# Where 144 modulation sums sit on VectorE: eight more per layer among the latent heads, four fewer in the early merge, three fewer in the feed-forward

### Which function is being tuned?

```python
# first block, per layer l
o_a, o_b, o_c, o_d = diff_attention, gated linear attention, latent attention, window attention
gates = sigmoid(gate_logits)                       # 4 x 1024 columns
merged = sum_n (branches[n] @ w_branch[l, n]) * gates[n]
h = h + rms_norm(merged @ w_out[l])
h = h + rms_norm(conv_ffn(rms_norm(h), ffn_w_up[l], ..., ffn_w_down[l]))   # D_FF = 2816, 22 tiles

# second block
cond = silu(c)
for i in range(2):
    mod = cond @ ada_w[i] + ada_b[i]               # 9 * 1024 numbers: 72 tiles of 128 per layer
    ...                                            # feed-forward, mixer, feed-forward, all modulated by mod
```

### What does the change do?

The latent heads take two sums at each of their eight places in a layer instead of one, the first four merge tiles one instead of two, and the feed-forward's up projection takes its first at j = 9 instead of j = 3, so three fewer (those at j = 3, 5, 7). Per layer that is 8 more, 4 fewer and 3 fewer, 73 instead of 72; the tiles run out inside the last layer's down projection, which takes 12 instead of 14. Nothing else is changed, and no sum is added or left out.

```diff
-        ADA = {"head": 2, "mla": 1, "merge": 4, "early": 2}
+        ADA = {"head": 2, "mla": 2, "merge": 4, "early": 1}
...
                     hidden(j)
-                    if j % 2:
+                    if j % 2 and j > 8:
                         ada(1)
...
                     hidden(cv_sb[:, 2 * (j % 2), :], fs, j, "hid", l, j)
-                    if j % 2 and j > 2:
+                    if j % 2 and j > 8:
                         ada(1)
```

### Where does the old version spend its time?

The page is one execution under the profiler, slowest core; times in us unless marked ns, Lnnn a source line. Parts: engine busy times, 40 slices in busy tenths (PEclk is TensorE's granted clock), DMA queues, the critical chain, the costliest instruction groups (busy, mean ns, idle before and its releaser), DMA issues.

```text
span 2383.8 us, 41243 instructions
## 1 busy us (share of the span) xinstructions
PE 2260.5 (95%) x16564; PEld 2092.4 (88%) x16564; DVE 1460.7 (61%) x2612; ACT 1083.6 (45%) x1996; POOL 771.9 (32%) x727
## 2 busy tenths in 40 slices
PE   7999999899999999999899999999999999888998
PEld 6878679889987778699799899988999999888998
DVE  5865447588777764476798664476644644436543
ACT  5554332455446453413655544424544544445443
POOL 3431102126534631122265244214342242131441
PEclk9999899999999998999999999999999999999999
DMA  7763248546775742477467655644556556533554
GB/s 233 203 189 106 92 164 300 195 141 215 247 238 158 206 141 80 140 278 253 141 216 239 223 172 183 186 133 135 166 186 179 176 186 183 165 126 131 186 180 131
DMA packets 121949, 429.33 MB, mean 180 GB/s; under 512 B 14959, under 2 KB 16927, under 8 KB 121632
## 3 DMA queue, kind: packets, MB, share of 16 engines
q1 hardware_dynamic: 94208, 333.80, 43.3%
q0 software_dynamic: 27408, 91.77, 13.3%
q10 hardware_dynamic: 144, 1.13, 0.1%
HBM read 425.55 MB, written 1.10 MB: 179 GB/s over the span
## 4 chain that ended last, share of the span: by engine, by line
PE 84%; DVE 8%; ACT 5%; issue 2%; POOL 1%; DMA 0%; SPq 0%; DVEq 0%; ACTq 0%
PE bank L386 21%; PE bank L388 20%; PE bank L387 20%; PE bank L751 5%; PE bank L376 3%; PE bank L474 2%; DVE ring_lo L1647 2%; ACT ring_hi L927 1%; PE bank L451 1%; PE bank L466 1%; PE bank L568 1%; DVE u L1635 1%; PE bank L610 1%; PE bank L611 1%; DVE cv_sb L1635 1%
## 5 line engine op out<-in xcount | busy, mean ns | idle before, releaser
L1647 DVE TENSOR_TENSOR ring_lo<-ring,ring_hi 128x1024 fp32r<-128x1024 f32 (+1 forms) x448 | 604.0, 1349 | 516.1 <-ACT ring_hi L927 515.6
L386 PE MATMUL bank<-x_hi,ring_hi 128*128 128x256 f32 (+2 forms) x3008 | 874.9, 291 | 24.7 <-POOL ring_lo L2411 6.0
L387 PE MATMUL bank<-x_lo,ring_hi 128*128 128x256 f32 (+2 forms) x3008 | 864.0, 287 | 0.0
L388 PE MATMUL bank<-x_hi,ring_lo 128*128 128x256 f32 (+2 forms) x3008 | 863.1, 287 | 0.0
L927 ACT ACTIVATE ring_hi<-ring 128x1024 fp32r<-128x1024 f32 (+1 forms) x550 | 566.8, 1034 | 322.9 <-PE bank L388 238.6
L386 PEld LDWEIGHTS bank<-x_hi,ring_hi 128*128 128x128 f32 x3008 | 577.1, 192 | 44.1 <-issue 23.1
L388 PEld LDWEIGHTS bank<-x_hi,ring_lo 128*128 128x128 f32 x3008 | 577.9, 192 | 0.0
L387 PEld LDWEIGHTS bank<-x_lo,ring_hi 128*128 128x128 f32 x3008 | 576.2, 192 | 0.5
L2411 POOL TENSOR_TENSOR ring_lo<-ring,ring_hi 128x1024 fp32r<-128x1024 f32 (+1 forms) x144 | 367.6, 2553 | 590.9 <-ACT ring_hi L927 324.5
L388 PE MATMUL bank<-hid_hi,ring_lo 128*128 128x256 f32 (+1 forms) x1056 | 299.3, 283 | 0.0
L386 PE MATMUL bank<-hid_hi,ring_hi 128*128 128x256 f32 (+1 forms) x1056 | 298.2, 282 | 0.0
(11 more groups left out here) (317 smaller groups left out, 2884.2 us busy)
## 6 DMA issues: line engine op xcount, KB each, us to landing
ring<-in_w_gu SPq DMA_DIRECT2D x192, 512.0 KB, 3.5
ada_ring<-in_ada POOLq DMA_DIRECT2D x144, 512.0 KB, 5.0
ring<-in_w_in SPq DMA_DIRECT2D x136, 512.0 KB, 4.5
ring<-in_ffn_up SPq DMA_DIRECT2D x104, 512.0 KB, 3.5
ring<-in_w_down SPq DMA_DIRECT2D x64, 512.0 KB, 3.5
ring<-in_w_branch SPq DMA_DIRECT2D x32, 512.0 KB, 4.0
ring<-in_ffn_down SPq DMA_DIRECT2D x32, 512.0 KB, 4.8
ring<-in_w_down SPq DMA_DIRECT2D x32, 384.0 KB, 3.3
```

The source lines that it names most:

```text
L386: pe.matmul(b[:, cs], ring_hi[:, i_hi, c0], x1, start=first and k == 0, stop=False)
L387: pe.matmul(b[:, cs], ring_hi[:, i_hi, c0], x2, start=False, stop=False)
L388: m = pe.matmul(b[:, cs], ring_lo[:, i, c0], x1, start=False, stop=last and k == nk - 1)
L1647: dve.tensor_tensor(ring_lo[:, i, 0:cols], ring[:, i, 0:cols], ring_hi[:, n % HIGH, 0:cols].bitcast(f32), ALU.subtract).then_inc(split(n)[ ...
```

### How long did it take before?

| | us |
|---|---|
| median of 3 runs | 2385.72 |
| lowest, highest | 2380.94, 2386.41 |
| the profiled execution's own time | 2385.57 |
| its span in the profile | 2383.8 |
| TensorE matmul busy | 2260.5 (95%) |
| VectorE busy | 1460.7 (61%) |
| ScalarE busy | 1083.6 (45%) |
| GpSimd busy | 771.9 (32%) |
| modulation sums (line 1666), 144 tiles | 171.6 |

### What happened to the run time?

About level: a run takes 0.36% less time than it did.

| | before | after |
|---|---|---|
| median, us | 2386.02 (7 runs) | 2376.36 (7 runs) |
| lowest, highest | 2380.94, 2387.50 | 2374.81, 2380.57 |
| ratio to before, 95% interval | | 0.9964 [0.9954, 0.9974] |
| span of the profiled execution | 2383.8 | 2375.2 |
| its mean granted TensorE clock | 0.972 | 0.977 |

The change made the kernel faster by 0.36%. Timed again beside other runs of the kernel before, the same changed kernel took 2377.28 us against 2383.56 us, ratio 0.9976 [0.9965, 0.9987]. The gain is clear of the noise in both comparisons; by the two ratios it is 6 to 9 us.

A forecast was written before the change was run, and what follows sets the result against it. TensorE, 95% busy, was taken to bound the kernel. 2385.7 - 1.1 (load issue) + 1.6 (last latent head) - 0.5 (VectorE's relief) = 2385.7, rounded down to 2385.0 us for the clock; range 2379 to 2390.

The forecast's parts named there:

- the last term: Whole kernel: 2385.7 us rounded down to 2385.0 for a clock that may fall less after shorter waits.
- The load issue ahead of GpSimd's cut: Feed-forward up projection: without the 0.52 us load issue, cut and TensorE's restart come 0.54 us sooner per layer, 1.1 us.
- VectorE's relief: Feed-forward: three sums of 1.2 us fewer per layer give at most 1.9 us per layer; 0.5 us counted in all.
- the one of 1.9 us: Feed-forward: largest TensorE wait on VectorE thought left behind the removed sums, the cap on the gain per layer.
- The early merge: Early merge: four sums fewer per layer gain nothing, because TensorE runs on without waits there.
- The last latent head: Last latent head: a second 1.2 us sum delays the reciprocal by about 0.8 us per layer, 1.6 us lost in two.
- The first three heads: First three latent heads: VectorE has slack, since TensorE has the next head's projections before it wants the scaled scores.
- Late tile loads in the latent heads: Latent heads: late loads delay VectorE and cuts about 1 us at 16 places, 2393 us; slower by over 0.3% got 0.06.

The follow-up runs named there:

- 29 copies: Changed kernel plus 29 overwritten copies of one product in tile 10 of the second block's first feed-forward, 3.5 us of TensorE work: 2379.78 us.

### Why was the prediction wrong?

It said 2385.0 us, range 2379 to 2390, and 0.88 for no change beyond 0.3%. Measured: 2376.36 us against 2386.02, ratio 0.9964 [0.9954, 0.9974]; timed again 0.9976 [0.9965, 0.9987].

**Main cause.** Moving the sum at j = 3 out of each layer's up projection makes the kernel faster; with that one sum per layer moved alone it took 2378.19 us against 2384.38. Of these 6 us only about 1.8 are a shorter wait of TensorE (3.1 to 2.2 us in layer 1, 2.9 to 2.0 in layer 0). The larger part, an estimated 3 to 4.5 us, is TensorE's granted clock: mean 0.9756 over 8 runs against 0.9737 over 29, at 1.7 us for 0.001 (how runs of one kernel differ) or 2.4 us (if TensorE set the time throughout). It is higher in stretches that the change doesn't touch, where the same work, coming a little earlier, meets fewer falls to 1.2 GHz at the pauses between stages. The firmest piece lies between the end of layer 0 and the top of layer 1: from about 690 to 770 us, with nothing moved there, the stretch takes 80.0 us in all five profiles without the sum at j = 3 and 82.1 to 82.2 in all three with it. The direct effects and this piece make 1.8 + 2.1 = 3.9 of the 6 us; where the rest falls differs between executions. That the amount of TensorE's work does not by itself set the time was seen by adding work to the changed kernel behind all that was changed: 1.9 us more work took it from 2377.28 to 2383.00 us, 3.5 us more work only to 2379.78. The first cost more than its length, the second did not; that the second kernel is also the faster of the two is likely, but their intervals against the kernel before overlap.

**The step that failed** was the last term: that the clock was worth rounding 2385.7 down to 2385.0. The trace before had it in view, a granted clock of 0.88 in 690 to 760 us and 0.94 in 1545 to 1700 us; after, 0.93 and 0.99. The runs put it at an estimated 3 to 4.5 us, not 0.7, and 2.2 us of that stand in the one stretch from 690 to 770 us. The prediction priced only places where instructions were moved, and carried any shift to the end of the kernel one for one.

**The load issue ahead of GpSimd's cut** (said: 0.54 us per layer). Right in mechanism, too small: 0.9 us. Missed was that the sum also ran beside GpSimd's cast of the hidden tile, which took 1.33 us with it and 0.41 without; 0.6 us of it was given back by a slower cut (3.35 instead of 2.75 us). The Trainium skill, GPSIMD Engine Reference, section 1 (Specifications), says that GpSimd shares its SBUF interfaces with VectorE, with contention against VectorE instructions that have two SBUF inputs, which the sum has. By that rule the cast should stretch beside the sum, and the trace agrees: 1.33 us beside it and 0.41 without.

**VectorE's relief** (said: at most 1.9 us per layer, 0.5 in all). Nothing of it is seen: TensorE's waits on VectorE's cuts stay at 2.8 us in 1160 to 1240 us in both kernels. Both of them, the one of 1.9 us too, end before 1186 us, ahead of the removed sum. The prediction took that one to lie behind it; behind it there was none to win.

**The early merge** (said: nothing). Right: with the latent and merge parts alone, TensorE was busy 90.00 of 90 us in 340 to 430 us as before.

**The last latent head** (said: 0.8 us lost per layer). Right in kind, 0.5 us: TensorE still had other matmuls to do for a part of the delay. The first three heads lost nothing, as said: from one ScalarE instruction near 779 us to the last head's first exponential near 1005 us it took 225.3 us before and 225.2 after. With latent and merge parts alone the kernel was slower, 2386.55 against 2384.38 us, ratio 1.0013 [1.0004, 1.0023]; 1.0 us of that is this wait; the rest fits the lower clock (mean 0.9728 against 0.9737).

**Late tile loads in the latent heads** (said: the strongest way to a slower kernel, 2393). Not seen: VectorE's idle time ahead of the 144 sums went down, from 8.3 to 5.1 us.

**The range** was too narrow for the kernel at hand. The kernel before itself ran from 2377.46 us (clock 0.976) to 2388.50 (0.972); anything that shifts all later work can move the median by several us, and here it went to 2376.36, below the fastest of those 29.

What stays open: why the clock falls behind one pause and not behind another was not worked out, and how the falls divide over the later boundaries differs between executions of one kernel. The changed kernel's two profiles agree in 690 to 760 us, with 0.93 and 0.94, but have 0.99 and 0.97 in 1545 to 1700 us. With 12 more products in the kernel before, 1.4 us of work, a gain of 3.5 us was expected from the clock; it took 2386.58 us against 2384.38, so the clock's falls could be explained but not forecast. The sums at j = 5 and 7 were not moved alone.

### What carries over to other kernels?

When a TensorE-bound kernel pauses at many stage boundaries, look at the granted clock of each stretch before and after, untouched ones included, before giving a small gain a local cause: here an estimated 3 to 4.5 of 6 us came from there. Such a gain is repeatable, but it hangs on when the later work comes, and a small change elsewhere can take it away, as 1.9 us of added products did. To learn what an edit is worth by itself, compare how soon TensorE restarts at its place, and shift the later work by harmless products of several lengths. Two instructions on either side of an untouched stretch show what the clock did in it, in us. And before work is put on VectorE, look at what GpSimd does at that moment.

### What did the runs show of the hardware?

The same kernel's time follows its mean granted clock: 29 runs of the kernel before go from 2377.46 us at 0.976 to 2388.50 us at 0.972, and a line through all 29 falls by 1.7 us for 0.001 of clock. The Trainium skill, TensorE: Matmul & The Clock Gate, Part 1, says that the gate watches TensorE's activity on its own free-running beat, which a kernel's start doesn't reset, so that the point of change differs from run to run. The spread of these runs agrees.

Not expected, though, was how far the falls repeat all the same. Granted clock in 690 to 760 us is 0.88, 0.90 and 0.90 in the three profiled kernels that keep the sum at j = 3, and 0.93, 0.94, 0.94, 0.93 and 0.93 in the five profiles without it. Between the same two ScalarE instructions near 690 and 770 us the three take 82.1 to 82.2 us and the five 80.0. A change of 0.9 us at 520 us goes with another course of the clock 170 us later, in every profile. Two of the eight:

```profile
690.00:760.00 70.00, 61.14 (x393) 53.50 (x392) 50.28 (x120) 43.58 (x106) 24.28 (x24) 0.90 0.47 142
```

```profile
690.00:760.00 70.00, 61.82 (x413) 55.58 (x414) 52.08 (x125) 43.51 (x107) 24.62 (x24) 0.93 0.48 145
```

The first is the kernel with latent heads and merge changed alone, the second the changed kernel with 29 copies.
Beside VectorE's modulation sum, which reads two SBUF tiles, GpSimd's one-input cast of 128x256 took 1.33 us instead of 0.41. It ended 0.26 us behind the sum (1187.40 and 1187.14), so it may have stood waiting for most of this time and not run slower; which of the two is not shown.
